# Attention logits as two split products of 128 partitions in a hybrid decoder block

**Profiler page.** One profiled execution on the slowest core, in us unless ns is written; L12 is line 12 of the kernel. 1 busy time (PEld: TensorE's weight loads), 2 busy tenths in 40 slices (PEclk: granted clock), 3 DMA queues, 4 the chain that ended last, 5 costly groups with the idle time before them and its releaser, 6 DMA issues.

```text
span 1737.2 us, 25566 instructions
## 1 busy us (share of the span) xinstructions
PE 1731.3 (100%) x9296; PEld 1493.7 (86%) x9296; DVE 1326.6 (76%) x2373; ACT 715.9 (41%) x1099; POOL 942.3 (54%) x743
## 2 busy tenths in 40 slices
PE   9999999999999999999999999999999999999998
PEld 7788888888888888899999999888888888888887
DVE  6466512458799999999999998456888888888874
ACT  7444322443332222243343343444444444444464
POOL 6432344434347777777777777335666666564200
PEclk9999999999999999999999999999999999999999
DMA  5312122338774444144444444769999999999821
GB/s 211 106 62 74 61 98 96 118 140 330 250 243 157 147 157 146 61 165 165 158 159 158 158 155 170 247 209 328 376 370 378 367 377 367 377 364 374 305 85 49
DMA packets 155741, 361.21 MB, mean 208 GB/s; under 512 B 32096, under 2 KB 73056, under 8 KB 155488
## 3 DMA queue, kind: packets, MB, share of 16 engines
q1 hardware_dynamic: 101136, 257.47, 42.0%
q0 software_dynamic: 34816, 67.41, 10.9%
q10 hardware_dynamic: 19664, 34.70, 5.5%
HBM read 298.44 MB, written 61.01 MB: 207 GB/s over the span
## 4 chain that ended last, share of the span: by engine, by line
PE 99%; ACT 0%; DVE 0%; DMA 0%; issue 0%; ACTq 0%; DVEq 0%; POOL 0%; POOLq 0%
PE pair L655 18%; PE pair L657 18%; PE pair L656 18%; PE pair L893 18%; PE pair L917 7%; PE pair L916 7%; PE pair L915 7%; PE pair L708 1%; PE pair L773 1%; PE pair L793 1%; PE pair L857 1%; PE pair L764 1%; PE pair L716 0%; PE pair L1000 0%; PE pair L903 0%; DMA ka<-ncum 0%
## 5 line engine op out<-in xcount | busy, mean ns | idle before, releaser
L609 POOL DMA_INDIRECT gates<-gate_val,gate_at x384 | 445.5, 1160 | 152.9 <-issue 113.5
L579 POOL TENSOR_TENSOR wl<-raw,wh 128x1024 fp32r<-128x1024 f32 x85 | 205.5, 2424 | 295.3 <-ACT wh L1103 284.3
L1103 ACT ACTIVATE wh<-raw 128x1024 fp32r<-128x1024 f32 x266 | 279.7, 1056 | 148.0 <-PE pair L657 131.4
L655 PE MATMUL pair<-wh,act_h 128*128 128x512 f32 x768 | 299.0, 389 | 0.0
L657 PE MATMUL pair<-wh,act_l 128*128 128x512 f32 x768 | 298.8, 389 | 0.0
L656 PE MATMUL pair<-wl,act_h 128*128 128x512 f32 x768 | 298.8, 389 | 0.0
L1714 DVE TENSOR_TENSOR wl<-raw,wh 128x1024 fp32r<-128x1024 f32 x182 | 220.8, 1218 | 42.3 <-ACT wh L1103 41.8
L628 POOL DMA_INDIRECT picked<-score_dram,score_at x128 | 152.4, 1191 | 170.1 <-PE pair L657 110.1
L655 PE MATMUL pair<-hh,wh 128*128 128x512 f32 x456 | 182.2, 400 | 0.0
L657 PE MATMUL pair<-hh,wl 128*128 128x512 f32 x456 | 178.2, 391 | 0.0
L656 PE MATMUL pair<-hl,wh 128*128 128x512 f32 x456 | 177.7, 390 | 0.0
(11 more groups left out here) (295 smaller groups left out, 3501.5 us busy)
## 6 DMA issues: line engine op xcount, KB each, us to landing
raw<-stream SPq DMA_DIRECT2D x337, 512.0 KB, 4.1
score_dram<-gout ACTq DMA_DIRECT2D x128, 256.0 KB, 2.2
gates<-zeros SPq DMA_DIRECT2D x48, 512.0 KB, 6.2
score_in<-score_dram SPq DMA_DIRECT2D x128, 192.0 KB, 6.4
gate<-gates SPq DMA_DIRECT2D x128, 192.0 KB, 6.5
gates<-gate_val,gate_at POOLq DMA_INDIRECT x384
picked<-score_dram,score_at POOLq DMA_INDIRECT x128, 5.6
rows<-stream,row_at POOLq DMA_INDIRECT x128, 6.9
```

What stands on the lines that cost most here:

```text
L579: nc.gpsimd.tensor_tensor(wl[:, n % SL, :], raw[:, n % RAW, :], wh[:, n % SL, :].bitcast(F32), ALU.subtract).then_inc(lo_done, 1)
L609: nc.gpsimd.indirect_dma_start(gate_list, bass.IndirectOffsetOnAxis(ap=gate_at[:, r, k:k + 1], axis=0), gate_val[:, r, k:k + 1], None).the ...
L655: nc.tensor.matmul(out, ah, bh, start=start, stop=False)
L1103: nc.scalar.activation(wh[:, n % SL, :], raw[:, n % RAW, :], ACT.Copy).then_inc(hi_done, 1)
```

**Timings so far.**

- median of three runs: 1738.94 us
- profiled execution: 1738.9 us, span 1737.2 us
- TensorE matmul busy: 1731.3 us (100%)
- VectorE, ScalarE, GpSimd busy: 1326.6, 715.9, 942.3 us
- attention steps, 57.6 to 190.8 us: TensorE 133.20, VectorE 84.43, ScalarE 58.26 us busy
- granted TensorE clock there: 1.00
- chain that ended last, whole span: PE 99%

**Task.**

```python
def forgetting_attention(q, k, v, f_logit):
    log_f = jax.nn.log_sigmoid(f_logit.astype(jnp.float32))
    c = jnp.cumsum(log_f, axis=1).transpose(0, 2, 1)
    ...
    def block(args):
        qi, cqi, i = args
        logits = (jnp.einsum('bhqd,bhkd->bhqk', qi, kt).astype(jnp.float32) * scale
                  + cqi[..., :, None] - c[:, :, None, :])
        ...
        logits = jnp.where(mask, logits, -jnp.inf)
        w = jax.nn.softmax(logits, axis=-1)
        return jnp.einsum('bhqk,bhkd->bhqd', w.astype(vt.dtype), vt)

def reference(...):
        h = rmsnorm(x, g_mix[i])
        proj = h @ w_in[i]
        q, k, v, f_logit, gb, gc_in, xc, g_attn, g_conv = jnp.split(proj, IN_SPLITS, axis=-1)
        attn = forgetting_attention(...)
        conv = gb * causal_depthwise_conv(gc_in * xc, conv_w[i])
        ...
        merged = jnp.sum(gates * y_br, axis=0)
        x = x + merged @ w_out[i]
        x = x + peer(rmsnorm(x, g_ffn[i]), ...)
        ...
```

**Modification.** q and k are held as a rounded high part and the low part that is left, both in fp32r. `qa` holds the high part of q in both halves of the 128 partitions; `ka` holds the high part of k beside its low part; `qb` and `kb` hold the low part of q against the high part of k, with four gate rows (high and low parts of the cumulated gate, and constants). A logit block is the sum of two fp32r matmuls, at least 256 columns wide. ScalarE writes each q or k unit four times instead of twice, VectorE makes the low parts by two subtractions, and eight gate rows per pair are transferred instead of four. `qb` and `kb` take the memory of x, which is loaded a second time in the merge.

```diff
+        low_rows = ExitStack()
+        qb = sb("qb", [P, 2, 2, T], F32R, low_rows)
+        kb = sb("kb", [P, 2, 2, T], F32R, low_rows)
+        low_rows.close()
         x = sb("x", [P, DC, T], F32)
...
-        qa = sb("qa", [P, 2, 2, T], F32, att)
-        ka = sb("ka", [P, 2, 2, T], F32, att)
+        qa = sb("qa", [P, 2, 2, T], F32R, att)
+        ka = sb("ka", [P, 2, 2, T], F32R, att)
...
+                for i in range(DC // 2):
+                    if n == U_MERGE + RAW + 3 + 2 * i:
+                        if i == 0:
+                            sp.wait_ge(logits_ready, 2 * TT * PAIRS)
+                        load_x(i)
...
-                return slice(0, HD + 2) if e == 0 else slice(0, P)
+                return slice(0, HD + 4) if e == 0 else slice(0, P)
...
-                        pe.wait_ge(aug_in[pair % 2], 64 * (pair // 2 + 1))
+                        pe.wait_ge(aug_in[pair % 2], 128 * (pair // 2 + 1))
...
-                    nc.tensor.matmul(psum[3 + g % 2][:, 0:(qi + 1) * P], qa[rows(e), pair % 2, e, qi * P:(qi + 1) * P],
-                                     ka[rows(e), pair % 2, e, 0:(qi + 1) * P], start=True, stop=True).then_inc(logits_ready, 1)
+                    wide = max(2, qi + 1) * P
+                    bank, queries = psum[3 + g % 2][:, 0:wide], slice(qi * P, (qi + 1) * P)
+                    nc.tensor.matmul(bank, qa[:, pair % 2, e, queries], ka[:, pair % 2, e, 0:wide], start=True, stop=False)
+                    nc.tensor.matmul(bank, qb[rows(e), pair % 2, e, queries], kb[rows(e), pair % 2, e, 0:wide],
+                                     start=False, stop=True).then_inc(logits_ready, 1)
...
-                for e, (rq, rk) in enumerate(((HD, HD + 1), (0, 1))):
+                for e, row in enumerate((HD, 0)):
                     h = 2 * pair + e
-                    act.dma_start(qa[rq:rq + 1, pair % 2, e, :], cum[h:h + 1, :]).then_inc(aug_in[pair % 2], 16)
-                    act.dma_start(ka[rk:rk + 1, pair % 2, e, :], ncum[h:h + 1, :]).then_inc(aug_in[pair % 2], 16)
+                    for k, part in enumerate((cum_h, cum_l)):
+                        q_row, k_row = row + k, row + 2 + k
+                        act.dma_start(qb[q_row:q_row + 1, pair % 2, e, :].bitcast(F32), part[h:h + 1, :].bitcast(F32)).then_inc(aug_in[pair % 2], 16)
+                        act.dma_start(kb[k_row:k_row + 1, pair % 2, e, :].bitcast(F32), part[h:h + 1, :].bitcast(F32)).then_inc(aug_in[pair % 2], 16)
...
                 for e in range(2):
-                    r = slice(HD * e, HD * (e + 1))
-                    last = nc.scalar.activation(dst[r, pair % 2, e, :], psum[m % 3][r, :], ACT.Copy, scale=scale)
+                    r, across = own_rows(e), own_rows(1 - e)
+                    nc.scalar.activation(dst[r, pair % 2, e, :], psum[m % 3][r, :], ACT.Copy, scale=scale)
+                    last = nc.scalar.activation(other[across if kind == "q" else r, pair % 2, e, :], psum[m % 3][r, :],
+                                                ACT.Copy, scale=scale)
...
+                if kind in "qk":
+                    dve.wait_ge(mix_act, by_act(m) + 1)
+                    slot = (m + 3) // 5 % 2
+                    for e in range(2):
+                        r, across = own_rows(e), own_rows(1 - e)
+                        if kind == "q":
+                            last = nc.vector.scalar_tensor_tensor(out=qb[r, slot, e, :], in0=psum[m % 3][r, :], scalar=HD ** -0.5,
+                                                                  in1=qa[r, slot, e, :].bitcast(F32), op0=ALU.mult, op1=ALU.subtract)
+                        else:
+                            last = nc.vector.tensor_tensor(ka[across, slot, e, :], psum[m % 3][r, :],
+                                                           ka[r, slot, e, :].bitcast(F32), ALU.subtract)
+                    last.then_inc(mix_dve, 1)
+                    return
...
-                        if k % DC == DC - 1 and MIX[mu] in "xB":
+                        if k % DC == DC - 1 and MIX[mu] != "C":
                             mix_out(mu)
...
             for dc in range(DC):
+                if dc % 2 == 0:
+                    dve.wait_ge(x_in[dc // 2], 32)
                 dve.wait_ge(unit_used, U_OUT + dc + 1)
```

More of the change, by code:

```diff
@@ L246, in peer_block_kernel @@
         logf = sb("logf", [P, TT, HEADS], F32, att)
-        cum = sb("cum", [HEADS, T], F32, att)
-        ncum = sb("ncum", [HEADS, T], F32, att)
-        f_row = ncum
+        cum_h = sb("cum_h", [HEADS, T], F32R, att)
+        logits_f = ExitStack()
+        f_row = sb("f_row", [HEADS, T], F32, logits_f)
+        logits_f.close()
+        cum_l = sb("cum_l", [HEADS, T], F32R, att)
         convw = sb("convw", [P, TAPS, CC], F32, att)
@@ L457, in by_dve, with last_of, own_rows @@
         def by_dve(m):
-            return sum(k in "xB" for k in MIX[:m])
+            return sum(k in "xBqk" for k in MIX[:m])
+        def last_of(kind, m):
+            return max(k for k in range(m) if MIX[k] == kind)
+        def own_rows(e):
+            return slice(HD * e, HD * (e + 1))
         def wait_mix_out(eng, m):
-            if MIX[m] in "qkC":
+            if MIX[m] == "C":
                 eng.wait_ge(mix_act, by_act(m) + 1)
@@ L1196, in mix_out @@
                     if pair >= 1:
-                        act.wait_ge(mix_dve, 2 * pair - 1)
+                        act.wait_ge(mix_dve, by_dve(last_of("x", m)) + 1)
                     nc.scalar.activation(c_in, psum[m % 3][:], ACT.Copy).then_inc(mix_act, 1)
                     return
-                dst = qa if kind == "q" else ka
+                dst, other = (qa, qa) if kind == "q" else (ka, kb)
                 scale = HD ** -0.5 if kind == "q" else 1.0
@@ L1607, in _ @@
             norm(0)
[L1609 to L1613, removed]
+            link(nc.vector.memset(qb[0:HD, :, 1, :].bitcast(F32), 0.0))
+            link(nc.vector.memset(kb[0:HD, :, 1, :].bitcast(F32), 0.0))
+            nc.vector.memset(qb[0:4, :, 1, :].bitcast(F32), -1.0)
+            nc.vector.memset(kb[0:2, :, 1, :].bitcast(F32), 1.0)
+            nc.vector.memset(qb[HD:HD + 4, :, 0, :].bitcast(F32), -1.0)
             nc.vector.memset(z[:, 0:TAPS - 1], 0.0)
-            link(nc.vector.memset(ka[HD:HD + 2, :, 0, :], 1.0))
+            link(nc.vector.memset(kb[HD:HD + 2, :, 0, :].bitcast(F32), 1.0))
             nc.vector.memset(nmax[:], 0.0).then_inc(rows_ready, 1)
@@ L1627, in _ @@
             nc.vector.tensor_tensor(logf[:], fz, fa[:], ALU.subtract).then_inc(logf_ready, 1)
-            dve.wait_ge(cum_ready, 1)
-            nc.vector.tensor_copy(cum[:], psum[5][0:HEADS, :]).then_inc(cum_out, 1)
-            nc.vector.tensor_scalar(ncum[:], psum[5][0:HEADS, :], -1.0, None, ALU.mult).then_inc(cum_out, 1)
             def mix_out(m):
@@ L1648, in mix_out @@
                 link(nc.vector.tensor_tensor(conv_l[:, pair, :], cv, conv_h[:, pair, :].bitcast(F32), ALU.subtract))
+            mix_out(0)
+            dve.wait_ge(cum_ready, 1)
+            nc.vector.tensor_copy(cum_h[:], psum[5][0:HEADS, :]).then_inc(cum_out, 1)
+            dve.wait_ge(cum_out, 1)
+            nc.vector.tensor_tensor(cum_l[:], psum[5][0:HEADS, :], cum_h[:].bitcast(F32), ALU.subtract).then_inc(cum_out, 1)
+            mix_out(1)
             def head_done(head):
```

**Outcome.** The edit cost 0.9% of the run time.

The kernel became slower: 1754.23 us (median of ten runs, 1752.69 to 1763.79) against 1738.89 us before. The ratio is 1.009, with a 95% interval from 1.007 to 1.0109. The profiled execution took 1753.6 us, span 1751.9 us.

What follows compares the result with a forecast made beforehand. TensorE was taken to bound the attention stage. Logits -7.2, first-logit delay +2.5 and later waits +4 summed to -0.7 us against 1738.89; leaning a little lower gave 1736.5 us, range 1731.5 to 1741.5.

Steps and rivals of the forecast that it cites:

- a lean: Whole kernel: the forecast was set a little lower than the sum of -0.7 us, since the waits may partly hide.
- second load of x: In the merge, whose weights are staged well ahead: the reload of x costs nothing.
- logit products: Attention on TensorE: a head falls from 2.16 to about 1.26 us with two split products; eight heads, 7.2 us less.
- row issues in ScalarE's queue: Four more issues of 0.61 us delay the first logits 2.5 us; with second writes, 4 us of waits at pairs 2 and 3.
- hold ScalarE as much longer again: At the start of attention: issues for pair 1 follow those of pair 0 and hold ScalarE as long again; not priced.
- the new arithmetic is cheap: Pairs 2 and 3: second writes (1.2 us per unit), subtractions and row issues together give 2 us of wait at each place.
- The other side: Attention: ScalarE's longer queue delays exponentials in every pair, four waits of 3 us, about 1744 us; slower given 0.12.

**Why the prediction was wrong.**

The forecast was 1736.5 us, in a range up to 1741.5, and 1754.23 us was measured. Its terms add up to -0.7 us, or 1738.2; the other 1.7 us were a lean without a row behind it. The main cause of the loss is that two queues that are worked through in order were held: ScalarE's by the issues of the row transfers, which cost 11.3 us, and SyncE's by the wait ahead of the second load of x, which cost 7.3 us. Against that the cheaper logits gave 5.4 us.

| part | forecast | measured | shown by |
|---|---|---|---|
| logit products | -7.2 us | -5.4 us | only the logits changed on the kernel before: 1733.24 us |
| row issues in ScalarE's queue | +2.5 at the start, +4 later with the second writes | +11.3 us | all eight rows of each pair issued by SyncE in place of ScalarE, x loaded later in both: 1746.95 to 1735.64 us |
| second load of x | 0 | +7.3 us | loaded six weight units later: 1754.23 to 1746.95 us; alone on the kernel before: +6.9 us |
| the rest: ScalarE's second writes, VectorE's subtractions, the wait for eight rows at the start, x loaded again | in the lines above | +2.4 us | the difference of 1735.64 and 1733.24 us |

The measured parts follow each other from kernel to kernel, so that they add up to the whole by themselves, and their sum proves nothing. Each carries the spread of two medians, some 2 to 3 us either way by their intervals. The one measured twice, the load of x, gives 7.3 and 6.9 us. The row issues are priced with all eight rows of a pair, of which the kernel before already issued four from ScalarE; what the four new ones cost alone was not run.

- **The step that failed outright: "the second load of x falls in the merge, whose weights are staged well ahead, and costs nothing."** The weights are staged ahead because SyncE issues them ahead, and the reload stands in that same queue. SyncE came to it at 167.7 us, 31.7 us before the last logits that it waits for. The units loaded ahead were used up meanwhile. It was not the consumer of the weights that stopped first: ScalarE stood 5.09 us at the rounding of the next unit, which TensorE did not yet need (it has no wait for a weight), and the copy of probabilities that TensorE did need came behind it. TensorE lost 4.6 us idle, and then ran at the 1.2 GHz level to about 210 us. With the wait alone put into the kernel before, TensorE waited the same 4.6 us. The 2 MB themselves cost nothing that shows: with the load six units later they were still moved, and the 4.6 us were gone.
- **The mis-sized term: the row issues.** The mechanism was named, but priced as 2.5 us before the first logits and 2 us at each of pairs 2 and 3. The wait before the first logits was 1.8 us. The issues for pair 1 right behind were seen ("hold ScalarE as much longer again") and given no price. Sixteen issues kept ScalarE's compute idle for 10.54 us, the first exponential moved from 60.4 to 65.5 us, VectorE took up its convolution work only after it, and TensorE waited 1.9 us at 73.2. At pairs 2 and 3 it waited twice each, 3.0 and 3.5 us together: once for the copy of the probabilities, and once for the low part of k, which VectorE could make only after ScalarE's delayed writes. The second of these waits was not in the forecast. With the rows issued by SyncE these waits of 1.9, 3.0 and 3.5 us went, but for 0.2 us, and 1.4 us stayed before the first logits. After the 1.8 us wait the clock was 0.57 from 60 to 64 us, about 1.7 us more by an estimate from these two figures.
- **Right: the price of the logits.** Worked out at 1.26 us a head, and 1.30 us in the trace. As a gain of the whole it was 5.4 us in place of 7.2, which the interval (3.3 to 9.0 us) does not tell apart; TensorE then came to the softmax results early and waited 0.7 us there.
- **Right in kind: the new arithmetic is cheap.** With all second writes and subtractions in place but both queues free, the kernel took 1735.64 us, ratio 0.9979 (0.9968 to 0.999) to before. The 2.4 us that it lacks to the logits alone are about what two waits of its trace differ by: 1.4 us for the eight rows before the first logits, where the logits alone have none, and 1.6 us at 75 us against 0.5 at the same step, where four writes of a q unit instead of two stand ahead of a copy of probabilities. That wait of 1.6 us is in the kernel after too, at 79.7 us. So the second writes did make a wait, of 1.1 us and at one place, but at the q unit of pair 1 and not at pairs 2 and 3 where the forecast put it; no wait there is left for the subtractions.
- **The other side** was forecast as a longer ScalarE queue, with four waits of 3 us and 1744 us. That mechanism was there in part, with six waits of 1.3 to 2.0 us behind the first logits in place of four of 3 us and a stretch at the lower clock. One of the six was for an exponential, three for copies of probabilities and two for the low part of k, and from 82 to 123 us there were none. The held weight queue was not among the cases.

The Trainium skill, on the page "DMA: Bandwidth & Descriptors" under "Issuing engines are not separate DMA queues", says that spreading DMA issues over engines only saves the time on the sequencer, "which is usually small relative to the DMA itself". The trace differs on the second half: one row of 2 KB takes 0.61 us to issue and 1.7 us (median) from issue to landing, and eight issues stand in line for 5.1 us; the last row is in use 2.2 us after its issue began. Moving this time from ScalarE's queue to SyncE's, with the same transfers, saved 11.3 us.

**What to carry to other kernels.**

A wait put into an issuing queue holds everything behind it, so read from the trace at what time the queue reaches that place, not at what time the transfer is needed; with a place six units later the wait of 4.6 us was gone here. Look then for the engine that meets the late data first and ask what else stands behind it in its queue: here it was the copies of probabilities behind a rounding that nobody needed yet. Small transfers have a price in the queue of the engine that issues them, 0.61 us each here, and an engine in a tight softmax loop was the wrong one to issue them. Added work of an engine that looks idle (ScalarE's second writes) costs where it stands just ahead of something that the busiest engine waits for, 1.1 us at one place here, and nothing that shows elsewhere.

**What the runs showed of the hardware.**

- A TensorE wait of 4.6 us was followed by matmuls at half pace, 0.43 us between 512-wide products against 0.23 and a granted clock of 0.50: for some 4.5 us in the kernel after, and for some 3 us in the kernel before with the wait for the last logits alone.
- Short waits did not do the same everywhere. After 1.8 us before the first logits the clock was 0.57 from 60 to 64 us (0.68 in the same stretch with x loaded later, again after 1.8 us); waits of 1.3 to 2.0 us at 73, 80, 124, 130, 165 and 170 us in the kernel after left it at 1.00, and so did 1.4 us before the first logits with the rows issued by SyncE. What tells these apart wasn't tried.
- Row transfers issued by SyncE take as long as ScalarE's, 0.59 to 0.61 us each; TensorE has no wait for a weight behind them.
